# A streaming encoder layer on eight cores: split weight tiles as three fp16 matmuls, more of them, and the helpers' work put in a new order

## The chip, the cores and the metric

One Trainium2 chip, all eight cores. Every core runs the same program on its own 136 of 1088 frames, with all the weights. The metric is the device time of the slowest core in microseconds (us). TensorE is called PE here, VectorE DVE, ScalarE ACT, GpSimd POOL and SyncE SP, as in the profile.

## The reference

One layer in float32 with d_model 1024, d_a = d_b = 512 and d_ff 2816, written with z = h @ w_in:

```
h  = rms_norm(x) * norm1_g
u  = a_val * sigmoid(a_gate)
u  = silu(layer_norm(causal_dwconv31(u) + b_dw_a))
yA = u @ w_a_out
yB = (b_g * causal_dwconv3(c_g * b_val)) @ w_b_out
x += (sigmoid(gA) * yA + sigmoid(gB) * yB) @ w_o
h  = rms_norm(x) * norm2_g
g, v = split(h @ w_up);  x += (silu(causal_dwconv3(g)) * v) @ w_down
y  = rms_norm(x) * final_g
```

Returned are y for both request groups and the last rows that each of the three convolutions has read, as states.

## The kernel before

**Layout.** Channels lie on the 128 partitions, frames in the columns: 168 columns at the start of a core (32 of history), 140 for mixer B and the ConvFFN's gates, 138 from there on. The weights are 944 tiles of 128 x 128. A unit is one block of 128 output channels, that is 4, 8 or 22 tiles that add up in one PSUM bank. PE goes through the units in the order of `unit_tiles()` (lines 76 to 92): gate and value of mixer A (AG, AV), three units for each block of B (BC, BV, BG), the merge gates of B (GB), y_b (YB), the merge gates of A (GA), y_a (YA), w_o (WO), gate and value of each of the 22 blocks f of the ConvFFN (FG, FV), and w_down (DN).

**The weight stream.** The tiles come in 59 chunks of 16 (1 MB). SP issues one after the other into a ring of 8 slots (lines 394 to 401); a slot is free when PE has done the whole units in it and DVE has lowered the split pieces in it. States and y are stored from the same queue behind the last chunk.

**Whole and split units.** A whole unit multiplies in float32, which is two matmul records a tile. A split unit works on pieces of 8 tiles: ACT writes the rounded weights w_hi as fp32r (`split_weights`, line 745), DVE the rest w_lo as fp16, in two halves of 512 columns (line 1030). The activations are split too, and stand side by side, so that one fp32r matmul with twice the columns takes w_hi, and one fp16 matmul takes w_lo with a 16-bit copy (`split_unit`, line 536). The second result lies apart in the bank, ACT copies it out (`copy_rest`) and DVE adds it. Split are 4 of 8 units of GA, all of WO, the values and 8 gates of the blocks from f = 4, and all of DN: 60 pieces.

**The helpers.** Every engine has one queue written out by hand, and semaphores tie them together. Six PSUM banks go round: unit n waits until unit n - 6 was evacuated. Between B's units DVE runs the taps of the 31-tap convolution for three of four channel blocks (line 981), while ACT makes the products of the fourth and POOL adds them (lines 719 and 454). The order of sums of squares, roots (`inverse_root`, `spread_root`) and copies sets when normalised tiles are there. In the ConvFFN the loop over f on DVE (lines 1158 to 1208) takes the gate, multiplies the value, sets the history columns, lowers pieces of a later block and does three taps; ACT rounds pieces three blocks ahead, takes silu and rounds the product; POOL multiplies silu and value, keeps states, makes the low half and the 16-bit copy, and before that normalises h2 (line 461). The first unit of w_down does its first 19 tiles before the last three blocks are there (`early_and_late`).

**The start.** Nine float32 matmuls on ones warm PE up. SP issues the first half of x, a quarter of chunk 0, the second half of x, and the other quarters. The mean of squares is taken behind AV(0), and its root is spread behind AV(1).

## Time and profile before

| what | value |
|---|---|
| runs of the kernel before | 257.39, 257.99 and 241.25 us; median 257.39 |
| profiled execution | 242.8 us; its span on the slowest core 241.2 us |
| spans of the eight cores in it | 235.3 to 241.2 us |
| busy: PE, PE's weight loads, DVE, ACT, POOL | 222.7, 216.9, 190.3, 128.7, 84.9 us |
| DMA queue 1 | 63.50 MB, 87.8% of 16 engines' span |
| chain that ended last | PE 54%, DVE 22%, issue 14%, DMA 3%, ACT 2% |

An engine's busy time is the time in which one of its records lies; consecutive records of one engine overlap a little, so the duration of a record is more than what it adds to a row of its kind. The time of an execution is a little more than the span of its slowest core.

### The profile page before, as it was taken

How to read it: one execution, taken by the hardware profiler on the slowest of the kernel's cores; microseconds unless marked ns; L12 is line 12 of the kernel's file. 1: busy time of each engine (PE TensorE's matmuls, PEld its weight loads, DVE VectorE, ACT ScalarE, POOL GpSimd, SP SyncE). 2: the span in 40 equal slices, each digit the busy share in tenths (PEclk: the TensorE clock that was granted, in tenths of full speed). 3: DMA queues.
4: the chain of work that ended last, by engine and by line, in shares of the span. 5: the costliest groups of instructions: out<-in, count | busy, mean ns of one | idle time of the engine just before them, and what ended most of it. 6: DMA issues, size and time to landing. Idle time of an engine off the chain costs nothing.

```text
span 241.2 us, 6823 instructions; the slowest of 8 cores (235.3 to 241.2 us)
## 1 busy us (share of the span) xinstructions
PE 222.7 (92%) x1924; PEld 216.9 (90%) x1924; DVE 190.3 (79%) x557; ACT 128.7 (53%) x324; POOL 84.9 (35%) x188
## 2 busy tenths in 40 slices
PE   7499999999995999999999999999999979999950
PEld 7499999999995999999999999999999969998940
DVE  1422789999999459888579999999999978993934
ACT  4101105568360259656729766666675669783830
POOL 2004204775000010000065766766776750211421
PEclk9779999999998899999999999999999997999996
DMA  6999999999999899999989999999999999980002
GB/s 153 274 303 329 329 341 317 334 330 314 352 325 338 254 260 330 257 281 312 311 266 273 273 289 341 318 346 318 326 330 308 311 326 266 181 5 4 4 0 94
DMA packets 12228, 64.06 MB, mean 266 GB/s; under 512 B 3488, under 2 KB 3744, under 8 KB 4768
## 3 DMA queue, kind: packets, MB, share of 16 engines
q1 hardware_dynamic: 12048, 63.50, 87.8%
q8 instruction: 16, 0.26, 0.5%
q14 instruction: 20, 0.16, 0.2%
q10 hardware_dynamic: 144, 0.14, 0.2%
HBM read 62.89 MB, written 0.74 MB: 264 GB/s over the span
## 4 chain that ended last, share of the span: by engine, by line
PE 54%; DVE 22%; issue 14%; DMA 3%; ACT 2%; DVEq 1%; another core or an unknown queue 1%; POOL 0%; SPq 0%; ACTq 0%; POOLq 0%
PE banks L531 25%; PE banks L548 19%; PE banks L558 9%; DVE sums L981 6%; DVE w_lo L1035 5%; DMA g_and_x<-x_second 3%; DVE conv_b L988 2%; DVE sums L1194 1%; DVE sums L1190 1%; DVE gate_rs L951 1%; DVE conv_b L985 1%; ACT gate_sig L710 1%; DVE merged L1251 1%; DVE gate_in L948 1%
## 5 line engine op out<-in xcount | busy, mean ns | idle before, releaser
L1035 DVE SCALAR_TENSOR_TENSOR w_lo<-w_ring,w_hi 128x512 f16<-128x512 f32 x120 | 84.5, 743 | 2.7 <-ACT w_hi L751 2.3
L751 ACT ACTIVATE w_hi<-w_ring 128x1024 fp32r<-128x1024 f32 x60 | 60.7, 1045 | 2.7 <-DMA w_ring<-weights 2.7
L548 PE MATMUL banks<-h_parts,w_hi 128*128 128x276 f32 (+1 forms) x304 | 49.0, 302 | 0.0
L531 PE MATMUL banks<-h_norm,w_ring 128*128 128x138 f32 (+1 forms) x384 | 45.7, 282 | 0.0
L531 PEld LDWEIGHTS banks<-h_norm,w_ring 128*128 128x128 f32 x384 | 45.5, 190 | 0.0
L548 PEld LDWEIGHTS banks<-h_parts,w_hi 128*128 128x128 f32 x304 | 41.0, 189 | 0.3
L548 PE MATMUL banks<-act_parts,w_hi 128*128 128x276 f32 x176 | 26.8, 307 | 1.7 <-DVE act_parts L1219 0.9
L436 POOL TENSOR_TENSOR root_col<-mean_col,minus_half 128x2 f32<-128x2 f32 x3 | 2.1, 703 | 72.9 <-DVE mean_col L912 72.9
L548 PEld LDWEIGHTS banks<-act_parts,w_hi 128*128 128x128 f32 x176 | 24.6, 200 | 2.6 <-issue 2.2
L558 PE MATMUL banks<-h,w_lo 128*128 128x138 f16 (+1 forms) x304 | 25.6, 224 | 0.0
L981 DVE SCALAR_TENSOR_TENSOR sums<-u,par,sums 128x148 f32<-128x148 f32 x87 | 24.7, 371 | 0.0
L531 PE MATMUL banks<-h_raw,w_ring 128*128 128x168 f32 x128 | 21.7, 335 | 3.2 <-DVE h_raw L934 3.2
L531 PEld LDWEIGHTS banks<-h_raw,w_ring 128*128 128x128 f32 x128 | 21.1, 213 | 3.4 <-issue 3.4
L531 PE MATMUL banks<-squares,w_ring 128*128 128x140 f32 x160 | 21.1, 285 | 0.0
L871 ACT ACTIVATE f_silu<-f_conv 128x138 f32<-128x138 f32 x22 | 7.0, 319 | 25.7 <-DVE f_conv L1194 25.6
L558 PEld LDWEIGHTS banks<-h,w_lo 128*128 128x128 f16 x304 | 18.3, 97 | 2.6
L531 PEld LDWEIGHTS banks<-squares,w_ring 128*128 128x128 f32 x160 | 19.7, 190 | 0.0
L477 POOL COPY f_state<-f_gate 128x2 f32<-128x2 f32 x44 | 12.9, 324 | 18.0 <-DVE f_gate L1176 18.0
L488 POOL TENSOR_TENSOR f_act<-gated_a,f_silu 128x138 f32<-128x138 f32 x21 | 19.0, 906 | 0.0
L454 POOL TENSOR_TENSOR conv_a<-conv_a,tap_product 128x148 f32<-128x148 f32 x30 | 15.0, 499 | 8.0 <-ACT tap_product L719 4.1
L757 ACT ACTIVATE f_value_rest<-banks 128x138 f32<-128x138 f32 x38 | 10.2, 270 | 11.4 <-PE banks L558 7.2
L531 PE MATMUL banks<-h,w_ring 128*128 128x140 f32 (+1 forms) x128 | 15.7, 282 | 0.0
(127 smaller groups left out, 293.7 us busy)
## 6 DMA issues: line engine op xcount, KB each, us to landing
w_ring<-weights SPq DMA_DIRECT2D x58, 1024.0 KB, 11.3
w_ring<-w_quarters SPq DMA_DIRECT2D x4, 256.0 KB, 7.3
g_and_x<-x_first SPq DMA_DIRECT2D x1, 340.0 KB, 3.0
g_and_x<-x_second SPq DMA_DIRECT2D x1, 336.0 KB, 6.6
par<-params SPq DMA_DIRECT2D x1, 295.0 KB, 10.7
y_t<-merged SPq DMA_DIRECT2D x1, 276.0 KB
y_t<-merged SPq DMA_DIRECT2D x1, 138.0 KB
y_t<-merged ACTq DMA_DIRECT2D x1, 138.0 KB
```

What stands on the lines that cost most here:

```text
L454: pool.tensor_tensor(conv_a[:, c, :], conv_a[:, c, :], product, ALU.add).then_inc(tap_pool, 1)
L477: kept = pool.tensor_copy(f_state[:, f, seg * HF:(seg + 1) * HF], f_gate[:, f % 2, at:at + HF])
L488: pool.tensor_tensor(f_act[:, (f - 1) % 2, :], f_value[:, (f - 1) % 2, :], f_silu[:, (f - 1) % 2, :], ALU.mult).then_inc(act_done, 1)
L531: last = pe.matmul(bank(n, width), w_ring[:, chunk % RING, at * P:(at + 1) * P], rhs(k), start=k == 0, stop=k == UNIT_K[n] - 1)
L548: last = pe.matmul(bank(n, 2 * width), w_hi[:, q % PIECE_RING, at * P:(at + 1) * P], parts(k), start=k == 0, stop=apart and k == UNIT_K[n] ...
L558: last = pe.matmul(bank(n + 1, width) if apart else bank_rest(n, width), w_lo[:, q % PIECE_RING, at * P:(at + 1) * P], low(k), start=apart ...
L751: act.activation(w_hi[:, q % PIECE_RING, :], raw_piece(q), ACT.Copy, scale=SCALE).then_inc(w_hi_done, 1)
L757: act.activation(dst, bank_rest(n, W_OUT), ACT.Copy, scale=scale).then_inc(rest_out, 1)
L871: act.activation(f_silu[:, f % 2, :], f_conv[:, f % 2, :], ACT.Silu).then_inc(silu_done, 1)
L981: dve.scalar_tensor_tensor(out, src, w, so_far, ALU.mult, ALU.add).then_inc(tap_a, 1)
L988: dve.scalar_tensor_tensor(out, shifted(k), weight(k), out, ALU.mult, ALU.add).then_inc(tap, 1)
L1035: split = dve.scalar_tensor_tensor(w_lo[:, q % PIECE_RING, cols], raw_piece(q)[:, cols], SCALE, w_hi[:, q % PIECE_RING, cols].bitcast(F32) ...
```

## The change

All split units become three fp16 matmuls a tile into one sum: rounded weights with rounded activations, rounded weights with low activations, low weights with rounded activations. ACT rounds weights (times 256) and activations to fp16, DVE makes the low half of a piece in one instruction of 1024 columns. The scale is taken back where a bank is read (`unscale`), so the second result, its copy and its addition are gone everywhere. Split are now also AV(2), AG(3) and AV(3), the units of blocks 0 and 1 of B, seven of GA, and from f = 3 all values and all gates but f = 7, 11, 15 and 19: 80 pieces, in a ring of 14.

Around it the queues are rearranged. The second half of x is issued ahead of the first quarter, warm-up is 18 matmuls, the mean of squares comes before AV(0) and the spread inside AG(1). h_norm covers all 168 columns, four tiles on POOL and four on DVE. DVE does two channel blocks of the long convolution, ACT and POOL the other two. In the ConvFFN, h2 is normalised on DVE, the first tap runs on ACT, DVE multiplies value by silu straight from the bank (from f = 3), and POOL keeps only the low half of the product; two pieces are prepared in each step; PE does the gate of f + 1 before the value of f. Four units of w_o and two of w_down share their late tiles. All states are copied into one tile on POOL and stored with one DMA.

```diff
+W_SCALE = 256.0
+H_SCALE = 16.0
+MERGED_SCALE = 4.0
+ACT_SCALE = 4.0
+
+
+SPLIT_B = 2
+SPLIT_MERGE = 7
+SPLIT_FROM = 3
+WHOLE_GATES = (7, 11, 15, 19)
+
+A_UNITS = [AV(2), AG(3), AV(3)]
+B_UNITS = [unit(j) for j in range(SPLIT_B) for unit in (BC, BV, BG)]
+GA_UNITS = [GA(m) for m in range(SPLIT_MERGE)]
+WO_UNITS = [WO(m) for m in range(KD)]
+F_UNITS = sorted([FG(f) for f in range(SPLIT_FROM, KF) if f not in WHOLE_GATES] + [FV(f) for f in range(SPLIT_FROM, KF)])
+DN_UNITS = [DN(m) for m in range(KD)]
...
-PIECE_RING = 7
+PIECE_RING = 14
...
+A_AND_B_BEFORE_LAST_GATE = B_FIRST + 2
+B_AFTER_GATES = B_FIRST + min(6, len(B_UNITS))
+B_BESIDE = [[q for q in range(B_AFTER_GATES + 3 * j, B_AFTER_GATES + 3 * j + 3) if q < GA_FIRST] for j in range(KB)]
+WO_ROUNDED_BESIDE_YA = [[], [4], [], [5], [], [], [], []]
+SHARED_WO = 4
...
+EARLY_BESIDE_WO = [0, 0, 1, 1, 0, 0, 0, 0]
+EARLY_BEFORE_FFN = 1
+EARLY_BESIDE = [2] * KF
+
+F_PIECES = iter(range(F_FIRST, PIECES))
+TAKE = lambda count: list(itertools.islice(F_PIECES, count))
+WO_BESIDE = [TAKE(n) for n in EARLY_BESIDE_WO]
+WO_BESIDE[0].append(WO_FIRST + 6)
+WO_BESIDE[1].append(WO_FIRST + 7)
+SPLIT_BEFORE_FFN = TAKE(EARLY_BEFORE_FFN)
+SPLIT_BESIDE = [TAKE(n) for n in EARLY_BESIDE]
+SPLIT_LAST = list(range(SPLIT_BESIDE[-1][-1] + 1, last_piece(3) + 1))
+SPLIT_DONE = max(SPLIT_BESIDE[-1] + SPLIT_LAST)
+SPLIT_AFTER = [[q for q in range(SPLIT_DONE + 1, PIECES)][3 * m:3 * m + 3] for m in range(KD)]
...
-WARM_UP = 9
+WARM_UP = 18
...
+H_NORM_POOL = 4
+
+TAPS_AHEAD = 8
+TAPS_FIRST = 0
+TAPS_BETWEEN = 0
+TAPS_BEFORE_CV = [0, 0, 5, 9]
+TAPS_BESIDE_YB = 4
+
+CONV_DVE = 2
+
+PRODUCTS = 6
...
+        ahead = [(k, CONV_DVE) for k in range(TAPS_AHEAD)]
+        TAPS_POOL = ahead + [tap for k in range(TAPS_A) for tap in
+                             [(k + TAPS_AHEAD, CONV_DVE)] + [(k, c) for c in range(CONV_DVE + 1, KA)] if tap[0] < TAPS_A]
...
-                sp.dma_start(w_ring[:, 0, 0:quarter], w_quarters[0]).then_inc(w_first[0], 16)
                 sp.dma_start(g1_and_x[:, X_CUT:], x_second).then_inc(x_in[1], 16)
-                for i in range(1, QUARTERS):
+                for i in range(QUARTERS):
...
-                def split_unit(n, width, parts, low, need=None, need_low=None, ks=None, apart=False):
+                def split_unit(n, width, hi, lo, need_hi=None, need_lo=None, ks=None):
...
+                        rounded = w_hi[:, q % PIECE_RING, at * P:(at + 1) * P]
+                        if need_hi:
+                            need_hi(k)
+                        pe.matmul(bank(n, width), rounded, hi(k), start=k == 0, stop=False)
+                        if need_lo:
+                            need_lo(k)
+                        pe.matmul(bank(n, width), rounded, lo(k), start=False, stop=False)
...
+                        last = pe.matmul(bank(n, width), w_lo[:, q % PIECE_RING, at * P:(at + 1) * P], hi(k),
+                                         start=False, stop=k == UNIT_K[n] - 1)
...
+                mean(sum_x, mean_of_d, W_ALL, ADD_X)
                 unit(AV(0), raw, W_ALL)
-                mean(sum_x, mean_of_d, W_ALL, ADD_X)
-                for j in range(1, KA):
-                    unit(AG(j), raw, W_ALL)
-                    unit(AV(j), raw, W_ALL)
-                    if j == 1:
-                        spread_root(ROOT_X, W_ALL)
-                pe.wait_ge(h_norm_done, KD)
+                unit(AG(1), raw, W_ALL, None, range(1))
+                spread_root(ROOT_X, W_ALL)
+                unit(AG(1), raw, W_ALL, None, range(1, KD))
+                unit(AV(1), raw, W_ALL)
+                unit(AG(2), raw, W_ALL)
+                pe.wait_ge(h_norm_done, H_NORM_POOL)
+                pe.wait_ge(h_norm_here, KD - H_NORM_POOL)
+                pe.wait_ge(h_hi_done, KD)
+                pe.wait_ge(h_lo_done, KD)
+                normed_unit(AV(2), 0, W_ALL)
...
+                    for m in range(SHARED_WO):
+                        split_unit(WO(m), W_X2, lambda k: merged_hi[:, k, :], lambda k: merged_lo[:, k, :],
+                                   from_late(merged_hi_done, KD), from_late(merged_lo_done, KD), ks)
...
+                def round_h(k):
+                    if k < H_NORM_POOL:
+                        act.wait_ge(h_norm_done, k + 1)
+                    else:
+                        act.wait_ge(h_norm_here, k - H_NORM_POOL + 1)
+                    act.activation(h_hi[:, k, :], h_norm[:, k, :], ACT.Copy, scale=H_SCALE).then_inc(h_hi_done, 1)
+
+                sigmoid_gate(0)
+                for k in range(H_NORM_POOL, KD):
+                    round_h(k)
+                for k in range(H_NORM_POOL):
+                    round_h(k)
+                round_weights(0)
+                sigmoid_gate(1)
+                round_weights(1)
+                sigmoid_gate(2)
+                for q in range(2, B_FIRST + 1):
...
+                    act.wait_ge(f_gate_done, f + 1)
+                    act.activation(f_conv_acc[f % 2], f_gate[:, f, 0:W_OUT], ACT.Copy,
+                                   scale=col("dw_f", f)).then_inc(tap_first, 1)
+                    pieces = SPLIT_BESIDE[f + 1] if f + 1 < KF else SPLIT_LAST[:1]
+                    for q in pieces[:1]:
+                        round_weights(q)
+                    if f:
+                        act.wait_ge(act_done, f)
+                        act.activation(act_hi[:, f - 1, :], f_act[:, (f - 1) % 2, :], ACT.Copy).then_inc(act_hi_done, 1)
                     if SPLIT_FROM <= f + 1 < KF:
                         gate_out(f + 1)
-                    if f == KF - 1:
-                        round_act(f - 1)
-
-                    act.wait_ge(tap_f, TAPS_F * (f + 1))
-                    if f >= 2:
-                        act.wait_ge(act_done, f - 1)
+                    for q in pieces[1:]:
+                        round_weights(q)
+
+                    act.wait_ge(tap_f, (TAPS_F - 1) * (f + 1))
                     act.activation(f_silu[:, f % 2, :], f_conv[:, f % 2, :], ACT.Silu).then_inc(silu_done, 1)
...
+                def lower_weights(q):
+
+                    dve.wait_ge(w_hi_done, q + 1)
+                    dve.scalar_tensor_tensor(w_lo[:, q % PIECE_RING, :], raw_piece(q), W_SCALE,
+                                             w_hi[:, q % PIECE_RING, :], ALU.mult, ALU.subtract).then_inc(w_lo_done, 1)
...
+                for k in range(H_NORM_POOL, KD):
+                    dve.tensor_tensor(h_norm[:, k, :], h_raw[:, k, :], rs1[:, :], ALU.mult).then_inc(h_norm_here, 1)
+                raw_gate_u(0)
+                for k in range(H_NORM_POOL, KD):
+                    lower_h(k)
+                for k in range(H_NORM_POOL):
+                    lower_h(k)
+                lower_weights(0)
+                raw_gate_u(1)
+                gate_in_of(2)
+                lower_weights(1)
+                dve.wait_ge(gate_done, 3)
+                gated_u(2, gate_sig[:, 0, :], unscale(AV(2)))
+                for q in range(2, A_AND_B_BEFORE_LAST_GATE):
+                    lower_weights(q)
+                dve.wait_ge(*evacuated(AG(3)))
+                gated_u(3, gate_sig[:, 1, :], unscale(AV(3)))
+                for q in range(A_AND_B_BEFORE_LAST_GATE, B_AFTER_GATES):
+                    lower_weights(q)
...
+                        dve.scalar_tensor_tensor(f_act[:, f % 2, :], bank(FV(f), W_OUT), ACT_SCALE * unscale(FV(f)),
+                                                 f_silu[:, f % 2, :], ALU.mult, ALU.mult).then_inc(act_done, 1)
...
+                    pieces = SPLIT_BESIDE[f]
...
+                    for q in pieces[:1]:
+                        lower_weights(q)
                     if f:
                         value(f - 1)
...
+                    acc = f_conv_acc[f % 2]
+                    dve.wait_ge(tap_first, f + 1)
+                    dve.scalar_tensor_tensor(acc, g[:, 1:1 + W_OUT], col("dw_f", KF + f), acc,
+                                             ALU.mult, ALU.add).then_inc(tap_f, 1)
+                    for q in pieces[1:]:
+                        lower_weights(q)
+                    dve.wait_ge(tap_f, 2 * f + 1)
+                    dve.scalar_tensor_tensor(f_conv[:, f % 2, :], g[:, 2:2 + W_OUT], col("dw_f", 2 * KF + f), acc,
+                                             ALU.mult, ALU.add).then_inc(tap_f, 1)
```

## Rows read from the trace of the kernel before

**Rows 1.** The page's first line.
```profile
span 241.2 us, 6823 instructions; the slowest of 8 cores (235.3 to 241.2 us)
```
**Rows 2.** Three stretches: length, busy of PE, PEld, DVE, ACT, POOL; clock, DMA share, GB/s.
```profile
18.00:78.00 60.00, 57.28 (x463) 57.11 (x462) 51.26 (x182) 23.73 (x68) 19.60 (x40) 0.99 1.00 330
...
90.00:139.00 49.00, 48.64 (x435) 47.31 (x434) 41.67 (x134) 33.35 (x91) 12.76 (x29) 1.00 0.98 288
139.00:175.00 36.00, 36.00 (x345) 34.96 (x344) 34.91 (x88) 22.94 (x55) 24.45 (x51) 1.00 0.99 323
```
**Rows 3.** The chain of waits in order of time: start, us, what.
```profile
16.50 4.56 PE banks L531 x32
...
71.48 4.82 DVE w_lo L1035 x8
...
138.72 1.96 PE banks L531 x16
...
205.00 2.85 PE banks L548 x22
207.85 1.38 PE banks L558 x22
```
**Rows 4.** PE in order of time: start, us, line, tiles, [idle before, releaser].
```profile
9.80 6.41 PE L531 MATMUL banks<-h_raw,w_ring 128*128 128x168 f32 x24 [3.21 <-DVE h_raw L934]
...
30.30 3.98 PE L531 MATMUL banks<-h_norm,w_ring 128*128 128x140 f32 x32
...
68.11 5.82 PE L531 MATMUL banks<-q_b,w_ring 128*128 128x138 f32 x48
76.65 3.79 PE L531 MATMUL banks<-q_b,w_ring 128*128 128x138 f32 x16 [2.72 <-DVE merged L1052]
...
115.67 3.30 PE L531 MATMUL banks<-h,w_ring 128*128 128x140 f32 x26
...
122.16 0.48 PE L579 MATMUL sums<-root_diag,ones 128*128 128x140 f32 x2 [0.35 <-DVE root_diag L916]
...
199.08 4.55 PE L548 MATMUL banks<-act_parts,w_hi 128*128 128x276 f32 x22
```
**Rows 5.** The page's groups: busy us, mean ns of one, idle before.
```profile
L558 PEld LDWEIGHTS banks<-h,w_lo 128*128 128x128 f16 x304 | 18.3, 97 | 2.6
```
**Rows 6.** DVE in order of time: two gates of mixer A, then B and taps.
```profile
27.29 0.33 DVE L948 TENSOR_TENSOR gate_in<-banks,rs 128x168 f32<-128x168 f32 x1
...
29.48 0.33 DVE L948 TENSOR_TENSOR gate_in<-banks,rs 128x168 f32<-128x168 f32 x1
...
41.93 0.23 DVE L999 TENSOR_TENSOR cv<-banks,c_gate 128x76 f32<-128x76 f32 x1
...
44.92 5.12 DVE L981 SCALAR_TENSOR_TENSOR sums<-u,par,sums 128x148 f32<-128x148 f32 x18
```
**Rows 7.** POOL in order of time: conv taps, then its subtraction in the ConvFFN.
```profile
45.06 11.41 POOL L454 TENSOR_TENSOR conv_a<-conv_a,tap_product 128x148 f32<-128x148 f32 x18 [0.63 <-ACT tap_product L719]
...
186.09 0.48 POOL L469 TENSOR_TENSOR act_parts<-f_act,act_parts 128x138 fp32r<-128x138 f32 x1
```
**Rows 8.** DVE in order of time: one step of the ConvFFN's loop.
```profile
185.00 0.29 DVE L1152 SCALAR_TENSOR_TENSOR gated_a<-banks,f_value_rest 128x138 f32<-128x138 f32 x1
...
186.15 0.97 DVE L1035 SCALAR_TENSOR_TENSOR w_lo<-w_ring,w_hi 128x512 f16<-128x512 f32 x1
...
187.82 0.30 DVE L1171 TENSOR_TENSOR f_gate<-banks,f_gate_rest 128x140 f32<-128x140 f32 x1
```
**Rows 9.** ACT in order of time: a piece of chunk 17, then a ConvFFN step.
```profile
68.32 1.06 ACT L751 ACTIVATE w_hi<-w_ring 128x1024 fp32r<-128x1024 f32 x1 [0.54 <-DMA w_ring<-weights]
...
147.52 0.32 ACT L871 ACTIVATE f_silu<-f_conv 128x138 f32<-128x138 f32 x1 [2.08 <-DVE f_conv L1194]
...
147.96 2.00 ACT L751 ACTIVATE w_hi<-w_ring 128x1024 fp32r<-128x1024 f32 x2
```
**Rows 10.** DVE in order of time: its last addition from a bank.
```profile
232.40 0.30 DVE L1236 TENSOR_TENSOR gates_b<-banks,f_value_rest 128x138 f32<-128x138 f32 x1 [0.17 <-DVE f_value_rest L1232]
```

More of the change, by code:

```diff
@@ L87, in unit_tiles @@
     out += [("w_o", P * m) for m in range(KD)]
-    for f in range(KF):
-        out += [("w_up", P * f), ("w_up", DF + P * f)]
+    gate, value = lambda f: ("w_up", P * f), lambda f: ("w_up", DF + P * f)
+    out += [gate(0), value(0), gate(1)]
+    for f in range(1, KF - 1):
+        out += [gate(f + 1), value(f)]
+    out += [value(KF - 1)]
     out += [("w_down", P * m) for m in range(KD)]
@@ L704, in _, with sigmoid_gate @@
                 copy_root(ROOT_X, rs1[:, :], W_ALL)
-                for j in range(KA):
+                def sigmoid_gate(j):
                     act.wait_ge(*evacuated(AG(j)))
@@ L737, in _ @@
-                for k in range(KD):
-                    act.activation(h_norm_low[:, k, :], h_norm[:, k, C_X2 - C_CV:], ACT.Copy,
-                                   scale=1 / SCALE).then_inc(h_norm_16, 1)
+                    act.activation(c_gate[:, j % 2, :], bank(BC(j), W_CV), ACT.Copy,
+                                   scale=unscale(BC(j))).then_inc(evacuated(BC(j))[0], 1)
+                    for q in B_BESIDE[j]:
+                        round_weights(q)
+                    conv_a_products(j * per_b, per_b)
@@ L754, in copy_rest, with round_ga @@
-                def copy_rest(n, dst, scale=1.0):
-                    act.wait_ge(unit_done, n + 1)
-                    act.activation(dst, bank_rest(n, W_OUT), ACT.Copy, scale=scale).then_inc(rest_out, 1)
-                late = -(-(len(TAPS_POOL) - (KB - 1) * EARLY) // KD)
+                    act.activation(dst, bank(n, W_X2), ACT.Sigmoid, bias=col("b_gate", b),
+                                   scale=unscale(n)).then_inc(evacuated(n)[0], 1)
+                def round_ga(*pieces):
+                    for q in pieces:
+                        if q < SPLIT_MERGE:
+                            round_weights(GA_FIRST + q)
@@ new lines, in _ @@
+                    if m >= KD - 2:
+                        round_ga(m - (KD - 2))
+                round_ga(2, 3, 4)
+                for c in range(KA):
+                    act.wait_ge(centred_done, c + 1)
+                    act.activation(squares[:, c, 0:W_X2], centred[:, c, :], ACT.Square).then_inc(sq_done, 1)
+                round_ga(5)
+                merge_gate(GA(0), gates_a[:, 0, :], 0)
+                round_ga(6)
+                merge_gate(GA(1), gates_a[:, 1, :], 1)
+                round_ga(7)
@@ new lines, in _ @@
+                merge_gate(GA(2), gates_a[:, 2, :], 2)
+                copy_root(ROOT_LN, rs_ln[:, :], W_X2)
+                merge_gate(GA(3), gates_a[:, 3, :], 3)
+                for c in range(KA):
+                    act.wait_ge(x_hat_done, c + 1)
+                    act.activation(q_sig[:, c, :], x_hat[:, c, :], ACT.Sigmoid, scale=col("ln_a_g", c),
+                                   bias=col("ln_a_b", c)).then_inc(q_sig_done, 1)
+                merge_gate(GA(4), gates_a[:, 4, :], 4)
@@ L981, in conv_a_tap @@
                         dve.scalar_tensor_tensor(out, src, w, so_far, ALU.mult, ALU.add).then_inc(tap_a, 1)
-                def conv3(out, shifted, weight, tap, done):
-                    dve.tensor_scalar(out, shifted(0), weight(0), None, ALU.mult).then_inc(tap, 1)
-                    for k in range(1, 3):
-                        dve.wait_ge(tap, done + k)
-                        dve.scalar_tensor_tensor(out, shifted(k), weight(k), out, ALU.mult, ALU.add).then_inc(tap, 1)
                 dve.wait_ge(pads, 2)
@@ new lines, in _, with lower_ga @@
+                    for q in B_BESIDE[j]:
+                        lower_weights(q)
+                for i in range(at, len(taps) - TAPS_BESIDE_YB):
+                    conv_a_tap(i)
+                def lower_ga(*pieces):
+                    for q in pieces:
+                        if q < SPLIT_MERGE:
+                            lower_weights(GA_FIRST + q)
+                lower_ga(0)
+                for i in range(len(taps) - TAPS_BESIDE_YB, len(taps)):
+                    conv_a_tap(i)
```

681 lines of the change are left out of this document (267 added, 414 removed).

## The prediction

> **What bounds the kernel now.** The span is 241.2 us [rows 1] and the execution took 242.8, so 1.6 lie around it. The runs shown have a median of 257.39 and a lowest of 241.25; the sum goes against the profiled one, 6% under that median, and forecasts a time of that kind.
>
> The table by stretch comes first [rows 2]. From 18 to 78 us PE is busy 57.3 of 60 us and DVE 51.3, and the DMA engines have a share of 1.00 at 330 GB/s. From 139 to 175 PE is busy all 36.0, DVE 34.9, and the DMA share is 0.99 at 323 GB/s. PE is the bound, but two others stand right behind it: what PE is spared counts only as far as DVE and the weight stream follow.
>
> The chain of waits gives the prices [rows 3]. A float32 tile is two matmuls: 1.96 us for 8 tiles of 140 columns, 0.245 each; with 168 columns 4.56/16 = 0.285. A split tile of w_down takes (2.85 + 1.38)/22 = 0.192, and its fp16 pass alone 1.38/22 = 0.0627. Eight half pieces lowered back to back take 4.82 us, 0.60 each.
>
> PE in order of time [rows 4] shows where it loses more than that. Before 9.80 it waits 3.21 us, and 24 matmuls then take 6.41 instead of 24 x 0.1425 = 3.42. Before 76.65 it waits 2.72, and 16 have a record of 3.79 where the chain gives 16 others 1.96. At 199.08, after waiting for the last activations, 22 take 4.55, later ones 2.85. Each stop is paid twice, since PE comes back at about half speed.
>
> **PE's tiles.** A new split tile is three fp16 passes: 3 x 0.0627 = 0.188; with 168 columns 0.225, in proportion. 480 tiles are split now (60 pieces of 8), 640 afterwards. The old ones gain 0.004 to 0.008 each, 3 us in all. Of the others, 24 of mixer A go from 0.285 to 0.225 (1.4 us), 48 of B and 24 of the gates from 0.245 (4.1), and 64 net in the ConvFFN (3.7). PE is relieved of 12 us. That is the smaller half of the change; the rest is the order of the helpers.
>
> That each pass loads its own weights is already so in the row of 0.0627. A load record lasts 0.097 [rows 5], so it must overlap, and it does. The Trainium skill (TensorE: Matmul & The Clock Gate, Back-to-back issue gap) speaks against the change here: for streams of load and matmul at 128 columns it gives about 81 ns a matmul. By that a tile would be 0.243, no better than float32; the trace says 62.7 ns, and it decides.
>
> **DVE's prices.** A start-to-start gap is what counts, since records overlap. 138 columns cost about 0.21 to 0.28 (a loop step below); 512 cost 0.60, so 1024 in one instruction cost 0.60 + 512 x (0.60 - 0.21)/374 = 1.14. Bounds: 0.60, if it ran twice as fast with an fp16 operand (the loop would then be held by the stream, below), and 1.20, two old halves (0.1 a step more). I take 1.14, the slope between two rows. A gate of A costs 29.48 - 27.29 = 2.2, a B group 44.92 - 41.93 = 3.0, a convolution tap 5.02/18 = 0.28 [rows 6]. DVE gets 20 more pieces (23 us) and loses 31 taps of conv A (9), 22 first taps of the FFN (6) and the dependent waits between taps.
>
> **The start.** On SP's queue x_second moves ahead of the first weight quarter: 256 KB, 0.8 us at 330 GB/s, so h_raw is whole at 8.9 instead of just before 9.80; the quarter lands that much later, behind nothing but warm-up. Twice the warm-up keeps PE at work until about 7.3, so I let the first units run at full speed: first unit done at 10.9, sum of squares 11.9, its root 2.5 to 3 behind, rs1 at 15.9. The root's place in PE's order moves up by a unit and a half, too. That head start is then spent. DVE normalises four tiles (1.1), does gate 0 (2.3) and lowers eight tiles (2.0, to 21.5; PE, whose whole queue now waits for them, gets there at 22.0), then piece 0, gate 1 and piece 1 (to 26.3), gate 2 and pieces 2 to 4 (30.7), the last gate (31.6) and pieces 5 to 8 (36.2). The new split units wait for pieces 1 and 2: A ends at 29.1 instead of 30.30.
>
> **B to w_o.** B has 48 tiles of 0.188 and 48 of 0.245, the gates 64 of 0.245: y_b begins at 65.3 instead of 68.11 [rows 4]. Four B groups (12) and 58 taps (16.2) bring DVE from 36.2 to 66.2 with piece 0 of the gates and its waits on B; merges and one piece bring the adding up to 69.6. PE needs it at 71.1, so the stop at 76.65 goes: y_b ends at 73.4 instead of 80.4. What is late next is POOL: it gets 62 taps instead of 31. At 0.63 (18 in 11.41 [rows 7], one channel in a chain) it ends at 71, at the mean record of 0.5 at 67; I take no stall, and 0 to 2.5 us as bounds. Two short stops remain in the gates for the variance and its root (0.9). Seven split gates and one whole give 87.6, y_a 95.3, w_o 64 x 0.188 = 12.0 more: 107.3 instead of 115.67. Four shared late tiles give PE 3.8 us of early work where the last merged tile takes 2. The spread of the root follows 6.5 us behind, as now (122.16), so rs2 is there at 114.0. Gain so far 8.4.
>
> **ConvFFN.** A loop step of DVE is now 187.82 - 185.00 = 2.82 us with one piece [rows 8]. Its first 1.15 (to 186.15) hold value and gate columns, half a piece (0.60) and the first tap (0.28): 0.27 for the former two. The other 1.67 hold a half and two taps, 1.16, and 0.5 of waiting, for one tap on another and beside POOL: the half at 186.15 lasts 0.97 while POOL subtracts [rows 7]. The new step has two pieces (2.28), value and columns (0.27) and two taps (0.56), with a piece between them in place of the wait: 3.1. POOL keeps one subtraction a step, so 0 to 0.3 is added. ACT's step is silu and rounding of act 0.44, two pieces 2.0 [rows 9] and two small ones of 0.2, 2.9. PE's mean step is (15 x 3.0 + 4 x 3.5)/19 = 3.1. A chunk at 330 GB/s takes 3.17. All four are level; I take 3.2. The new waits: ACT waits for DVE's gate columns before the first tap, with a rounding queued behind; DVE waits for that tap behind a whole piece (1.14), which covers it.
>
> In front come eight normalisations on DVE, eight lowerings and a piece (5 us), then steps 0 to 2 with FG(4) on PE held by the bank of value 0: step 3 begins at 129.9. 19 x 3.2 lead to 190.7, and silu, product, high and low half to 192.4; now w_down gets going at 199.08. The stream allows it: chunk 17 landed at 68.3 [rows 9], and chunk 54, which the last step needs, can land at 68.3 + 37 x 3.17 = 185.6.
>
> **w_down and the end.** Two units share 38 early tiles (7.1 us) beside the last steps; 138 remain, 26.0, plus 1.7 for slow matmuls after the waits. DVE has 9 pieces left instead of about 20, all covered. PE ends at 220.1. From DVE's last addition to the end it is 241.2 - 232.4 = 8.8 [rows 10], and a hand-off of 0.1 lies ahead of it. Five state stores on SP become one behind six copies on POOL; SP has no other work between the last chunk and y, which covers them. Sum: 229.0, with 1.6 around it **231 us**. Errors: stages before the ConvFFN -3 to +4 (POOL among them), the step -2 (at the stream's limit) to +4: 224 to 238.
>
> **Rivals.**
> - *POOL is late in front of LayerNorm.* If its taps start late too and cost 0.63, the mean comes 4 us after PE needs it, and PE comes back slow (2): 237. For it: ACT's products and its roundings share one queue. Against: two channels alternate.
> - *DVE's loop takes 3.57*, the durations of the records without their overlap, because the hand-offs to ACT are exposed. 19 x 0.37 = 7, steps 0 to 2 and w_o 3 more: 241, no change. For it: DVE was already at 97%.
> - *The stream is the bound.* From 90 to 139 us it ran at 288 GB/s with a share of 0.98 [rows 2]. If this is all that memory gives beside the busier helpers, a chunk takes 3.64, chunk 54 lands at 203, the loop ends near 209.5: 248. At 273 it is 255. The point from which it decides is 288. Against: in that stretch slots came free late, and 330 was held for 60 us when they came early.
> - *The weight loads bind.* If a pass takes the load record's 0.097, 640 x 3 x 0.034 = 66 us come on top: 297. Against: the row of 22 passes. By the 81 ns of the Trainium skill's page named above it would be 35 us instead.
> - *The change does not reach PE.* Without the stops only 3 us of the old split tiles are sure; it ends like the second case, at 241, and its chance is inside that one's.
>
> **How the numbers follow.** The forecast has 0.60, POOL 0.08, the slow loop 0.18, the stream 0.11, the loads 0.03. Faster by over 2% (under 238, about what a measurement here tells from no change) takes the first two, 0.68; within 2% the third, 0.18; slower 0.14. The likeliest time is 231; from 223 to 246 the range takes in the first three cases and leaves out the last two and some edges.
>
> **What would show it.** Right: the second batch of matmuls at full speed; no PE wait in y_b; w_o ending near 107; fp16 passes 0.063 apart; one lowering record of about 1.2 us; DVE steps near 3.2 with PE waiting a little in the ConvFFN. Wrong: ACT or DVE waiting for w_ring by over 5 us in sum (the stream), a step over 3.5, or PE stopped in front of the mean by POOL's last tap.

## The result and the profile after

The changed kernel takes 0.9865 of the time of the kernel before, interval 0.9824 to 0.9905: 1.35% faster, where 231 against 242.8 us, 5%, was forecast. The gain is clear of zero, but inside the 2% that the prediction counted as no change. In many executions of both kernels some pairs of cores ran at a lower granted clock, so ratios compare undisturbed executions alone, and where stages or cores are compared below, only cores with a mean granted clock of 0.94 or more are meant unless the text says otherwise. Five such executions lie between 236.9 and 240.5 us; the profiled one, 240.51, is the longest of the five, so its slowest core shows the trouble at its worst.

By core the picture is better than by the slowest core. Before, such cores have medians of 236.9 to 237.6 us in four sets of executions (single ones 234.5 to 240.2); afterwards 124 of them have a median of 233.1, but range from 228.7 to 239.0. The time is that of the slowest core, and the wider spread took a part of the gain.

Two groups of the page after, and its first line (columns: out<-in, shapes, count | busy us, mean ns of one | idle before, releaser):

```profile
span 239.0 us, 7791 instructions; the slowest of 8 cores (229.2 to 239.0 us)
...
L928 DVE SCALAR_TENSOR_TENSOR w_lo<-w_ring,w_hi 128x1024 f16<-128x1024 f32 x80 | 97.3, 1229 | 5.2 <-ACT w_hi L710 5.2
L710 ACT ACTIVATE w_hi<-w_ring 128x1024 f16<-128x1024 f32 x80 | 82.5, 1046 | 14.9 <-DMA w_ring<-weights 14.9
```

The 14.9 us at the end of the second group are the sign that the prediction had named as showing it wrong: ACT waiting for w_ring by more than 5 us. 9.2 of them lie in the ConvFFN's loop, 1.8 just in front of it, the rest before 90 us. It could mean that memory was too slow. For the loop the table by stretch of the same core says otherwise (columns as in [rows 2]):

```profile
125.00:142.00 17.00, 14.40 (x200) 14.02 (x200) 16.48 (x34) 12.99 (x25) 3.47 (x3) 1.00 0.93 298
142.00:157.00 15.00, 13.36 (x195) 12.65 (x194) 15.00 (x29) 13.49 (x30) 4.92 (x5) 1.00 0.81 240
157.00:169.00 12.00, 11.73 (x178) 11.52 (x175) 9.95 (x19) 8.20 (x18) 1.63 (x3) 1.00 0.98 317
169.00:183.00 14.00, 12.64 (x184) 12.10 (x185) 13.49 (x27) 12.82 (x27) 2.60 (x4) 1.00 1.00 347
```

From 142 to 157 us the DMA engines have a share of 0.81 and move 240 GB/s; from 169 to 183 they move 347. They were short of transfers, not of rate. Why, the order of time tells (start, us, engine and line, what, count, [idle before, releaser]; the rows of SP are issues of weight transfers, 1 MB each):

```profile
72.94 0.47 PE L560 MATMUL sums<-total,mean_of_a 128*128 128x138 f32 x2 [1.64 <-DVE total L923]
...
77.91 0.47 PE L560 MATMUL sums<-total,mean_of_a 128*128 128x138 f32 x2 [1.17 <-DVE total L923]
...
108.41 1.06 ACT L710 ACTIVATE w_hi<-w_ring 128x1024 f16<-128x1024 f32 x1 [1.82 <-DMA w_ring<-weights]
...
109.57 1.23 DVE L928 SCALAR_TENSOR_TENSOR w_lo<-w_ring,w_hi 128x1024 f16<-128x1024 f32 x1 [2.23 <-ACT w_hi L710]
...
111.94 4.99 PE L527 MATMUL banks<-h,w_ring 128*128 128x140 f32 x26 [2.25 <-ACT h L827]
...
142.27 3.05 SPq L426 DMA_DIRECT2D w_ring<-weights  x4
...
154.51 2.12 PE L527 MATMUL banks<-squares,w_ring 128*128 128x140 f32 x16
...
156.77 1.94 SPq L426 DMA_DIRECT2D w_ring<-weights  x4
...
168.87 2.02 SPq L426 DMA_DIRECT2D w_ring<-weights  x4
...
169.39 0.30 DVE L1170 SCALAR_TENSOR_TENSOR f_act<-banks,f_silu 128x138 f32<-128x138 f32 x1 [1.76 <-ACT f_silu L867]
...
183.37 5.42 SPq L426 DMA_DIRECT2D w_ring<-weights  x7
```

From 142 us on, weights are issued in bursts of four to seven, with nothing between them. Each burst begins when PE has done a gate that was left whole: FG(11) runs from 154.51 to 156.6, the next issue is at 156.77; FG(7), FG(15) and FG(19) stand ahead of the other three in the same way. SP's own waits from 125 to 205 us (us in total, times, longest) say the same thing:

```profile
SPq L423 <- PE banks L527: 49.0, 5, 12.4
...
SPq L425 <- DVE w_lo L928: 1.5, 2, 0.8
```

L423 is the wait for a whole unit that still sits in the slot, L425 that for the lowering of its pieces. The split pieces are lowered ahead of PE and leave their chunk early (counted in the rows of L928 and L552, 6 pieces ahead of what PE has finished at 145 us, 8 at 165 and up to 10 at 195); a whole gate's weights are read by PE itself, from the ring. SP issues in order, so a chunk with a whole gate holds up every transfer behind it until PE gets there, and then the transfers queue up behind each other while ACT is already waiting for the first. The price is paid on DVE, which waits for a silu that stands behind ACT's late rounding, as in the row at 169.39: its steps from 140.3 to 155.8 us take 3.09 each, later ones up to 5.11.

The rows at 108 to 112 us are another stop behind a late chunk, in front of the ConvFFN: ACT's rounding of the first early piece waits for chunk 29, DVE's lowering waits for ACT, DVE's x2 additions are queued behind the lowering, and PE stops for 2.25 us.

### The profile page after: what moved, and what is told of

Same layout as the page of the kernel before. It is cut to its first block, busy times and chain, and to the rows that moved or that the text cites. A ratio compares the mean times of both kernels' runs of the same rounds, so it can differ in the third digit from the quotient of the medians.

```text
span 239.0 us, 7791 instructions; the slowest of 8 cores (229.2 to 239.0 us)
## 1 busy us (share of the span) xinstructions
PE 209.8 (88%) x2582; PEld 204.0 (85%) x2582; DVE 185.4 (78%) x453; ACT 153.7 (64%) x336; POOL 61.9 (26%) x118
## 4 chain that ended last, share of the span: by engine, by line
PE 40%; DMA 20%; DVE 16%; issue 14%; ACT 5%; SPq 2%; DVEq 1%; POOL 0%; ACTq 0%; POOLq 0%
DMA w_ring<-weights 15%; PE banks L527 13%; PE banks L545 9%; PE banks L552 9%; PE banks L548 9%; DMA own<-own_history 5%; DVE sums L1011 4%; DVE w_lo L928 3%; ACT w_hi L710 2%; DVE f_conv L1206 1%; DVE h_norm L978 1%; SPq L418 1%; DVE merged L1070 1%; DVE total L923 1%; ACT h_hi L840 1%
## 5 line engine op out<-in xcount | busy, mean ns | idle before, releaser
L928 DVE SCALAR_TENSOR_TENSOR w_lo<-w_ring,w_hi 128x1024 f16<-128x1024 f32 x80 | 97.3, 1229 | 5.2 <-ACT w_hi L710 5.2
L710 ACT ACTIVATE w_hi<-w_ring 128x1024 f16<-128x1024 f32 x80 | 82.5, 1046 | 14.9 <-DMA w_ring<-weights 14.9
L545 PE MATMUL banks<-h_hi,w_hi 128*128 128x138 f16 (+2 forms) x464 | 63.2, 224 | 8.3 <-ACT w_hi L710 4.1
L548 PE MATMUL banks<-h_lo,w_hi 128*128 128x138 f16 (+2 forms) x464 | 63.1, 224 | 0.2 <-DVE h_lo L1115 0.2
L545 PEld LDWEIGHTS banks<-h_hi,w_hi 128*128 128x128 f16 x464 | 45.3, 98 | 10.9 <-issue 10.7
L548 PEld LDWEIGHTS banks<-h_lo,w_hi 128*128 128x128 f16 x464 | 45.3, 98 | 0.6 <-issue 0.3
L552 PE MATMUL banks<-h_hi,w_lo 128*128 128x138 f16 (+2 forms) x464 | 38.4, 224 | 0.6 <-DVE w_lo L928 0.6
L552 PEld LDWEIGHTS banks<-h_hi,w_lo 128*128 128x128 f16 x464 | 30.5, 98 | 1.0 <-issue 1.0
L545 PE MATMUL banks<-act_hi,w_hi 128*128 128x138 f16 x176 | 24.3, 231 | 2.2 <-ACT act_hi L860 1.1
L548 PE MATMUL banks<-act_lo,w_hi 128*128 128x138 f16 x176 | 24.2, 231 | 1.9 <-POOL act_lo L489 1.6
```

Source lines behind the costliest of these rows:

```text
L545: pe.matmul(bank(n, width), rounded, hi(k), start=k == 0, stop=False)
L548: pe.matmul(bank(n, width), rounded, lo(k), start=False, stop=False)
L552: last = pe.matmul(bank(n, width), w_lo[:, q % PIECE_RING, at * P:(at + 1) * P], hi(k), start=False, stop=k == UNIT_K[n] - 1)
L710: act.activation(w_hi[:, q % PIECE_RING, :], raw_piece(q), ACT.Copy, scale=W_SCALE).then_inc(w_hi_done, 1)
L928: dve.scalar_tensor_tensor(w_lo[:, q % PIECE_RING, :], raw_piece(q), W_SCALE, w_hi[:, q % PIECE_RING, :], ALU.mult, ALU.subtract).then_inc ...
```

## The experiments

All are edits of the changed kernel. "Cores" gives the number of undisturbed ones, their median span and range; "executions" an undisturbed whole time or ratio against the kernel before.

| kernel | cores: number, median (range) us | executions |
|---|---|---|
| before | four sets, 236.9 to 237.6 (234.5 to 240.2) | 238.85 to 241.87 us |
| changed | 124, 233.1 (228.7 to 239.0) | 0.9865 [0.9824, 0.9905] |
| e1, no whole gates | 24, 227.6 (225.9 to 228.8) | 229.64 against 239.51 us |
| e3, lead no longer grows | 30, 226.1 (223.2 to 228.6) | 229.43 against 239.51 us |
| e9, lead two pieces lower | 22, 228.3 (226.0 to 229.6) | - |
| e5, ring of 7 | 38, 240.6 (233.1 to 247.6) | 1.0278 [1.0124, 1.0433] |
| e6, no whole gates, ring of 7 | 40, 229.4 (226.0 to 232.3) | 0.9684 [0.9557, 0.9812] |
| e4, as e3, ring of 9 | 14, 225.5 (223.3 to 228.2) | - |
| e2, no early pieces, made up in the loop | 32, 234.8 (230.9 to 238.7) | - |
| e8, as e1, no early pieces | 30, 227.8 (226.0 to 228.8) | - |
| e10, as e1, sums a unit later | 32, 227.1 (225.3 to 229.7) | 230.95 against 238.85 to 241.42 us |
| e7, as e1, one piece in four steps | 26, 226.8 (225.3 to 232.1) | 229.37 against 239.95 to 241.87 us |
| e11, as e4, sums a unit later | 40, 224.7 (222.6 to 228.1) | 0.9522 [0.9461, 0.9583] |
| e12, e7, e10 and the ring of 9 | 40, 226.4 (224.5 to 230.4) | 230.21 against 239.95 to 241.87 us |

Two lengths are read from each trace: "rs2" is the start of the first multiplication by rs2 in front of the loop, "the loop" lasts from there to DVE's last act_lo. The changed kernel has rs2 at 116.5 to 121.0 by core (121.0 on the slowest) and a loop of 78.2 to 82.7 us. Up to rs2 the changed kernel, e1, e3 and e7 have the same instructions in the same order on PE, DVE, ACT and POOL, so a difference in rs2 among these four comes from the execution and not from the edit.

### e1: no whole gates

```diff
-WHOLE_GATES = (7, 11, 15, 19)
+WHOLE_GATES = ()
```

> All ConvFFN gates from f=3 on are split; the four whole f32 gates are gone. Theory S (slots): a whole gate's weights stay in their ring slot until TensorE reaches the gate, while the split pieces in front of and behind it were lowered up to 13 pieces earlier; SyncE issues in order, so transfers stop for 10 to 13 us and then come in bursts of 4 to 6. Without whole gates SyncE's waits follow VectorE's lowering alone: ScalarE's wait for w_ring in this stage, 14.9 us, falls under 5 us, and the stretch from rs2 (120.9) to the end of act_lo (203.5) shortens from 82.6 to about 78.5 us; ratio to the kernel before about 0.970. TensorE loses 4 x (2.12 - 1.46) = 2.6 us of work as well. Theory R (memory rate): the chunks cannot land faster than they do; waits stay near 15 us and the ratio near 0.985. Theory V (VectorE is the bound): four lowerings more, 4 x 1.14 = 4.6 us, land in the loop; ratio 1.00 or above.

One execution took 229.64 us against 239.51, 0.959. The loop is 76.5 us on all eight cores of its profile, at granted clocks of 0.86 to 0.87, and on all cores of e6, e8 and e10, which have no whole gates either, at clocks up to 0.995. ACT's wait for w_ring is gone from the loop on every core, and on core 3 from the whole span:

```profile
L710 ACT ACTIVATE w_hi<-w_ring 128x1024 f16<-128x1024 f32 x84 | 86.0, 1043 | 0.1
```

The same bytes come in some 9 us less than in the changed kernel (236.9 to 240.5), so the memory rate was not what made the loop long; the loop has two lowerings a step as before, and the four that are added, behind it, cost nothing that shows, so DVE's work was not either. The edit also spares PE 2.6 us by its expectation, but e3 gains as much with the whole gates still there. SP now waits for lowerings alone; on core 4 of e8 from 125 to 205 us:

```profile
SPq L425 <- DVE w_lo L928: 56.9, 21, 3.5
```

The loop lost 6 us to the ring on the slowest core, not the 4 that theory S gave it. The rest of the gain stands in front of it: at these clocks e1's own rs2 can't be compared, but in e7, which runs the same instructions up to there, it is 116.0 to 117.2.

### e3: the lead no longer grows

```diff
-EARLY_BESIDE = [2] * KF
+EARLY_BESIDE = [1 if f in (6, 10, 14, 18) else 2 for f in range(KF)]
```

> One piece instead of two is lowered beside four of the gate steps (6, 10, 14, 18), so that the lead of the lowering over TensorE does not grow by one at each whole gate; whole gates stay. Theory S: with the lead at 9 pieces or so instead of up to 13, a slot comes free about two steps (6 us) earlier against its use; ScalarE's wait for w_ring falls from 14.9 to under 6 us, rs2 to end of act_lo from 82.6 to about 79; ratio about 0.972. Theory R (memory rate): no change, 0.985. If VectorE's lowerings are what bounds, the four moved behind the loop give back up to 4.6 us in the loop and the gain is seen without any change of the waits.

229.43 us against 239.51. The whole gates are still there, and SP still waits 40.5 us for PE from 125 to 200 us, but the chunks now land before ACT needs them: on core 2 ACT's wait falls to 3.3 us, none of it in the loop, and the table by stretch shows a stream that is no longer starved:

```profile
L710 ACT ACTIVATE w_hi<-w_ring 128x1024 f16<-128x1024 f32 x80 | 82.1, 1044 | 3.4 <-DMA w_ring<-weights 3.3
```

```profile
142.00:157.00 15.00, 14.97 (x232) 14.79 (x230) 14.77 (x31) 13.53 (x31) 3.94 (x6) 1.00 1.00 303
157.00:169.00 12.00, 12.00 (x186) 11.98 (x184) 11.88 (x25) 10.72 (x25) 3.37 (x4) 1.00 1.00 332
169.00:183.00 14.00, 14.00 (x219) 13.98 (x217) 13.88 (x30) 12.71 (x29) 4.12 (x5) 1.00 1.01 338
```

PE is busy all the time from 157 to 183. The loop is 73.7 to 76.3 us. It mixes two things, though: a shorter lead, and four lowerings less for DVE in the loop. The next run keeps them apart.

### e9: the lead two pieces lower, two lowerings in every step

```diff
-EARLY_BESIDE_WO = [0, 0, 1, 1, 0, 0, 0, 0]
+EARLY_BESIDE_WO = [0] * 8
```

> The changed kernel, whole gates and all, without the two ConvFFN pieces beside w_o, and they are not made up for in the loop: the lowering is two pieces less far ahead at every step, at most 11 instead of 13, and each step still lowers two. Theory S: a chunk has 3.1 us more to land after its slot comes free, so ScalarE's waits for w_ring fall to about half (3 to 7 us instead of 5.5 to 14.9 by core), rs2 to end of act_lo is 77 to 79.5 us instead of 78.1 to 82.6, and undisturbed cores stand at 229 to 230.5 us against 233.1 of the changed kernel; ratio about 0.970. Rival (the gain of one piece in four steps came from VectorE, not from the lead): VectorE does the same work in each step of the loop here, so the waits and the loop stay as they are, and only rs2 is up to 1 us earlier; 232 us, 0.98.

A median of 228.3 us by core, under what was expected. On the two undisturbed cores of the profile the loop is 76.5 and 77.6 us, ACT's wait 2.7 and 1.7; core 7:

```profile
L710 ACT ACTIVATE w_hi<-w_ring 128x1024 f16<-128x1024 f32 x80 | 82.1, 1044 | 2.9 <-DMA w_ring<-weights 2.7
```

DVE's steps in the loop are those of the changed kernel. So it is the lead: lowering two pieces less far ahead is worth 4.8 us on the median core, most of it in the loop (rs2 is at 116.3 and 118.1 on these two). DVE's two lowerings less in front of rs2 can have a part in the rest.

### e5 and e6: a ring of 7

```diff
-RING = 8
+RING = 7
```

> The changed kernel with a ring of 7 chunks instead of 8, nothing else. Theory S (slots freed late): a chunk less in flight takes one ConvFFN step, 3.1 us, from the time that every transfer behind a whole gate has, so ScalarE's waits for w_ring grow from 5.5 to 14.9 us (by core) to 20 us or more and the stretch from rs2 to the end of act_lo from 78 to 82.5 us to 88 or more; ratio 1.01 or above. Theory R (memory rate): the same bytes at the same rate, within 1 us of the changed kernel (0.985).

> No whole gates (all split from f=3 on) and a ring of 7. If it is the whole gates that make slots scarce, a ring of 7 costs far less here than in the run with them: rs2 to end of act_lo 77 to 80 us against 76.5 with 8 slots, ratio 0.965 to 0.975. If 7 slots cost as much here (5 us or more, ratio 0.98 or above), the whole gates are only one of the things that use the ring up, and any lead of 9 pieces needs 8 slots.

With whole gates one slot less costs 4% on top: 1.0278, loops of 83.5 to 89.7 us on the undisturbed cores, and ACT waits 8.1 to 22.0. Core 6 (ACT's group, its table row, SP's waits):

```profile
L710 ACT ACTIVATE w_hi<-w_ring 128x1024 f16<-128x1024 f32 x80 | 82.3, 1045 | 22.0 <-DMA w_ring<-weights 22.0
```

```profile
142.00:157.00 15.00, 13.07 (x187) 12.10 (x185) 12.65 (x25) 11.01 (x24) 3.28 (x4) 1.00 0.92 277
```

```profile
SPq L423 <- PE banks L527: 129.4, 23, 14.3
```

Without them it costs 1.8 us on the median core (229.4 against 227.6), and the loop stays at 76.5; the loss lies in front, where rs2 comes at 117.4 to 120.4. Whole gates and slots act together, as theory S has it.

### e4: a ninth slot

```diff
-EARLY_BESIDE = [2] * KF
+EARLY_BESIDE = [1 if f in (6, 10, 14, 18) else 2 for f in range(KF)]
-RING = 8
+RING = 9
-PIECE_RING = 14
+PIECE_RING = 12
```

> As the run before (one piece beside the four gate steps), and the ring has 9 slots of a chunk instead of 8, at 12 buffers of pieces instead of 14 (the same space). Theory S: one chunk more in flight, 3.1 us more for every landing from the first chunk on; ScalarE's wait for w_ring under 3 us in the ConvFFN, and the wait for chunk 29 beside w_o (landed at 108.3, its slot freed at 97.5 when the second half of y_a was done) gone, since its slot is then that of chunk 20, freed some 4 us earlier: mean of x2 at 113 instead of 116.8; ratio about 0.960. Theory R: no change against the run before.

ACT's wait is 0 to 2.6 us on every core, none of it in the loop (at granted clocks of 0.87 to 0.91), but the median is only 0.6 us under that of e3. With the lead cut, eight slots were nearly enough. The expected ratio of 0.960 stays without an answer of its own, as no execution of e4 can be compared as a whole.

### e2 and e8: no early pieces

e8 has the edit of e9 and no whole gates; e2 has that of e9 and makes up for the two pieces:

```diff
-EARLY_BESIDE_WO = [0, 0, 1, 1, 0, 0, 0, 0]
-EARLY_BEFORE_FFN = 1
+EARLY_BESIDE_WO = [0] * 8
+EARLY_BEFORE_FFN = 3
```

> No ConvFFN piece is rounded or lowered beside w_o (two were); all three early pieces come behind the last w_o unit. Theory Q (queued behind a late chunk): ScalarE's wait for chunk 29 at 108.41 kept VectorE's lowering, the x2 sums and the mean behind it; without it the mean of x2, at 116.8 now, comes at 111 to 112 and rs2 at about 115.5 instead of 120.9. The end follows if the weights do: ratio about 0.970 (4 us) if the ring keeps up, about 0.980 if the slots then bind more (S). Rival: the wait only moves, as the first ConvFFN step needs the same pieces, and the mean comes at 115 or later; ratio 0.985.

> No whole gates, and the two ConvFFN pieces that were lowered beside w_o are not lowered there; the lead of the lowering stays two pieces lower all the way (in the earlier run without early pieces the two came into the loop's first step, 2 x 1.14 = 2.3 us of VectorE, and the loop was 81.6 to 84.9 us long). Theory Q (queued behind a late chunk): rs2 at 116.5 on every core instead of 116.5 to 121.0, and with the loop at 76.5 this is 1 to 3 us off the slowest core; ratio 0.950. Rival: chunk 29 is on time once the ring runs even, or VectorE's lowerings are needed sooner than they come: same as without whole gates alone, 0.959, or worse with ScalarE's or TensorE's waits for pieces in the loop.

In e2 no core shows ACT waiting for chunk 29 in front of the loop: rs2 is at 116.4 to 116.9 on all undisturbed cores. But the loop is 81.6 to 84.9 us, since two lowerings now stand in its first step and the lead is as long as ever, and the median core is 1.7 us slower than in the changed kernel. Whether the edit moved rs2 is not shown. In e8 rs2 is at 116.3 to 117.3, but with the early pieces it is at 116.0 to 117.2 in e7 and at 116.6 to 117.5 in e3, whose instructions up to there are those of the changed kernel. What differed was the transfer: on the slowest core of the changed kernel chunk 29 was issued at 97.5 and landed 10.8 us later, on core 4 of e7 it was issued at 96.0 and landed 7.7 us later. So the late rs2 of the profiled execution belongs in part to that execution; why its chunks came later stays open. What e8 does show is the new bound (core 4, columns as above):

```profile
140.00:160.00 20.00, 19.57 (x323) 19.32 (x321) 20.00 (x39) 18.54 (x40) 7.14 (x7) 1.00 1.00 331
160.00:192.00 32.00, 29.63 (x486) 29.23 (x484) 31.35 (x63) 28.69 (x60) 11.80 (x13) 1.00 1.00 333
```

DVE is busy 51.35 of 52 us, and the stream runs at 331 to 333 GB/s beside it.

### e10: LayerNorm's sums a unit later

```diff
-MEAN_AT_YB, VAR_AT, SPREAD_AT = 6, 1, 3
+MEAN_AT_YB, VAR_AT, SPREAD_AT = 7, 2, 4
```

> No whole gates, and TensorE takes the LayerNorm's mean, variance and spread one unit later (before y_b 7, GA 2 and GA 4 instead of 6, 1 and 3). TensorE stood 1.64, 1.17 and 0.43 us before them (72.94, 77.91, 81.70). If these stops are TensorE's own loss, y_a ends 2 us earlier (95.5 instead of 97.4) and the ratio is about 0.952. Rival: VectorE's chain (total, centred, squares, x_hat, q_a) sets the start of y_a, the mean comes no earlier to VectorE than now but later, so y_a begins later by up to 1.5 us: ratio 0.96 to 0.965.

PE's stop for the mean, 1.27 to 1.29 us in e8, shrinks to nothing on core 6 and to 0.36 on core 7:

```profile
72.77 0.47 PE L560 MATMUL sums<-total,mean_of_a 128*128 128x138 f32 x2
```

```profile
71.92 0.47 PE L560 MATMUL sums<-total,mean_of_a 128*128 128x138 f32 x2 [0.36 <-DVE total L923]
```

On these two cores DVE adds w_o's first result at 100.8 and 100.1, in e8, which keeps the old places, at 100.9 to 101.7. On core 6, where ACT finds its chunks, rs2 comes at 115.8; on core 7 ACT waits 2.1 us for a chunk beside w_o, and rs2 is at 117.1. The median is 0.5 us better than e1's. y_a ends at 95.8 and 94.9, against 96.0 to 96.7 in e8: about 1 us earlier, where 2 were expected. So PE's stops were partly its own loss, and a late chunk can take the gain back.

### e7: one piece in four steps

```diff
-WHOLE_GATES = (7, 11, 15, 19)
+WHOLE_GATES = ()
-EARLY_BESIDE = [2] * KF
+EARLY_BESIDE = [1 if f in (8, 12, 16, 20) else 2 for f in range(KF)]
```

> No whole gates, and one piece instead of two beside the gate steps 8, 12, 16 and 20. Without whole gates VectorE had no idle time from 140 to 192 (51.35 busy of 52, steps of 3.09 us) and TensorE 49.20 of 52. Theory V (VectorE now bounds the loop): four lowerings moved behind it take up to 4 x 1.14 = 4.6 us from rs2 to the end of act_lo, until TensorE is the bound: 72.5 to 74 us instead of 76.5, and w_down, which needs six pieces for its first two units and finds five, may give back 1 us; undisturbed cores at 224 to 226 instead of 227.6 us, ratio 0.945 to 0.955. Rival: TensorE's order of gates and values waits for pieces at once when the lead is 5 instead of 9; no gain, 0.96.

The loop is 73.8 us on every core, 2.7 less than in e1. DVE's start of each step says why it is not 4.6 (core 4; the second step has one piece):

```profile
147.87 0.16 DVE L1185 COPY_PREDICATED f_gate<-own,par 128x4 f32<-128x4 int32 x1
...
150.09 0.34 DVE L1185 COPY_PREDICATED f_gate<-own,par 128x4 f32<-128x4 int32 x1
...
153.37 0.15 DVE L1185 COPY_PREDICATED f_gate<-own,par 128x4 f32<-128x4 int32 x1
...
156.46 0.15 DVE L1185 COPY_PREDICATED f_gate<-own,par 128x4 f32<-128x4 int32 x1
```

A step is 3.09 us; the one with a single piece takes 2.22, and the next 3.28. A lowering less is worth 6.18 - 5.50 = 0.68, not 1.14, because the piece had covered the wait of one tap for the other. Four times 0.68 are the 2.7. The median core gains only 0.8 us: w_down now finds four pieces fewer that are done, and from the end of the loop to its last act_lo matmul it takes 26.1 us on most cores, against 24.1 to 24.3 in e8.

### e11 and e12: what beats both kernels

e11 is e4 and the edit of e10; e12 is e7 with the edit of e10, RING = 9 and PIECE_RING = 12.

> The changed kernel with its whole gates, one piece at the steps 6, 10, 14, 18, 9 slots and 12 piece buffers, and the three LayerNorm sums one unit later on TensorE. With 8 slots the later sums let w_o begin 1 us earlier but rs2 stayed at 116.5 to 117, because ScalarE then stood 1.3 to 2.1 us longer for chunk 29. With the ninth slot that wait should be gone and the microsecond be kept: rs2 at 115 to 115.5, undisturbed cores at 224 to 225 instead of 225.5 us, ratio about 0.950. Rival: something else sets rs2 (the x2 sums on VectorE); 225.5 and 0.955.

> All that helped together: no whole gates, one piece at steps 8, 12, 16, 20, 9 slots with 12 piece buffers, LayerNorm sums one unit later. If the parts add up: rs2 at 115 to 115.5, loop 72.5 to 74 us, undisturbed cores at 222.5 to 224.5 us, ratio 0.94 to 0.945. If TensorE is the bound in the loop for either form, or a lead of 5 is too short, it is no better than the best of the others, 0.95 to 0.955.

e11 is the fastest kernel here: 0.9522 [0.9461, 0.9583], and rs2 comes at 115.2 to 117.5. It keeps the whole gates. On its fastest core, 3, ACT waits 0.7 us for w_ring:

```profile
L710 ACT ACTIVATE w_hi<-w_ring 128x1024 f16<-128x1024 f32 x80 | 82.0, 1044 | 1.1 <-DMA w_ring<-weights 0.7 <-PE banks L527 0.2
```

Those 0.7 us are the wait for chunk 29, which the ninth slot was expected to end; by core it is 0.5 to 1.2. The slot did free the issue, at 90.6 us on core 3 against 96.0 on core 4 of e7, but the chunk landed at 104.1 against 103.7. From 20 us until then the DMA engines have a share of 0.98 or more on both cores, at 322 to 337 GB/s: here it is the stream's rate that sets the landing, and not the slot.

e12 does not add the parts up. Its loop is the same 73.7 to 73.8 us as e11's (both have four steps with one piece), and it pays for the short lead at w_down as e7 does (26.0 to 26.1 us, 24.1 to 25.6 in e11).

## Why the prediction was wrong

**The step that failed** is "The stream allows it: chunk 17 landed at 68.3 [rows 9], and chunk 54, which the last step needs, can land at 68.3 + 37 x 3.17 = 185.6." It counted chunks at a rate and took every slot as free when its turn came. Chunk 17 did land at 69.1 on the slowest core. But of the 58 transfers the last seven, 54 among them, were not issued before 183.37; 54 was issued at 184.3 and landed at 198.4, 12.8 us after its forecast. In the loop rate was not short: e1 and e3 bring the same weights in time, e1 without the whole gates and e3 with a shorter lead, and e9 most of them. The rival "the stream is the bound" had the right symptom and the wrong cause: it put it down to memory's 288 GB/s, and the remark against it, that "in that stretch slots came free late", was the mechanism that came true, in another stretch. The code had both halves of it: the changed PIECE_RING of 14 and the wait at L423. The rival of DVE's slow loop, "241, no change", had nearly the time that came, but by another mechanism: steps that are not starved take 3.09 us and not 3.57.

**The sum, term by term.** Against a forecast span of 229.0 the slowest core has 239.0: rs2 comes at 121.0 instead of 114.0 (+7.0), the loop takes 82.5 instead of 78.4 (+4.1), and the rest 35.5 instead of 36.6 (-1.1). On the median core the first two are +3.8 and +2.7. The loop's part is the ring's: with the slots cured it is 76.5, less than forecast. Of the 7.0 in front, 2.1 are there when y_a ends; the others are the rows at 108 to 112 us and a sum that was too short, since e7 has rs2 at 116.0 to 117.2 and not at 114.0. e8's undisturbed cores stand at 227.5 to 228.4, and e1 as a whole at 229.64 against the forecast 231: there a late rs2 is made up for by a loop 1.9 us and an end about 2 us under their forecasts, which is luck in part.

**PE's tiles: right.** fp16 passes start 0.060 us apart (16 from 156.47 to 157.37), each with its own weights. The 81 ns of the Trainium skill (TensorE: Matmul & The Clock Gate, Back-to-back issue gap) don't hold in this trace either.

**DVE's price of a lowering: right.** The record is 1.23 us, start to start 1.14 (147.94 to 149.08 in e7), a loop step that does not wait 3.09 where 3.1 to 3.2 was forecast. What it is worth to take one out was not asked, and is 0.68.

**The start: right in kind.** rs1 is there at 16.4 on this core and 15.3 to 15.9 on the others (15.9 forecast). But A's end came at 30.28 instead of 29.1: PE stopped 0.90, 0.75 and 0.63 us for low halves and pieces.

**"The stop at 76.65 goes": missed.** POOL, which was weighed as the danger, is not what PE waits for. The rows at 72.94 and 77.91 name DVE's sums: they were forecast for 69.6 and were through at 72.8, with two lowerings between taps and merges. 1.64 and 1.17 us, and 0.43 for the root, instead of 0.9 in all: y_a ends at 97.4, not 95.3.

**The wait beside w_o: not counted.** The early piece's own price was there, but not what is queued behind ACT's wait for its chunk. It is 1.8 us of waiting on the slowest core and then PE's 2.25, paid twice; on four of eight cores ACT does not wait there. It is not the whole gates' doing: e3 has them, and rs2 at 116.6 to 117.5. How much of it the slots cause and how much the stream's rate stays open; a ring of 7 has ACT waiting 1.4 to 2.2 us there on four of six undisturbed cores in e6, and a ring of 9 still 0.5 to 1.2 in e11.

**w_down and the end: right.** 27.4 us where 27.7 was forecast, and 8.1 from there to the end instead of 8.9.

## What to carry to other kernels

A ring of buffers has to be counted in slots as well as in bytes per second: write down, for each transfer, which reader lets go of its slot last, and when, and look whether an in-order queue stands behind that. Data that one path takes early and another late should not share a ring, or the early path's lead must be kept short: here a longer lead made the stream later, and two pieces less of it were worth 4.8 us. Where the time is that of the slowest of several cores, forecast that core: the median core ended 4 us behind the forecast, the slowest 10.

## What the runs showed of the hardware

- Not every stop of PE is paid twice, as the prediction had it. After 1.64 us at 72.94 the next 15 matmuls took 1.93 us, and the granted clock was 1.00 from 65 to 97; after 2.15 us at 131.14 it was 1.00 too, from 130 to 140. After 2.25 us at 111.94 the next 26 took 4.99, and the clock was 0.80 from 110 to 115 us and 0.86 from 115 to 120, so that stretch lay partly on the lower level of 1.2 GHz; core 1 did not stop there and took 3.32 for the same 26.
- One core's weights came at 347 GB/s from 169 to 183 us, with all helpers at work and seven other cores running the same program, and at 361 in one slice of 6 us. The Trainium skill (HBM Reference, Specifications (TRN2)) gives about 358 GB/s for each core of a pair; this trace comes up to that, and the 288 of [rows 2] is no limit.
- Eight cores that run one program on equal amounts of data ended 229.2 to 239.0 us after their start while the ring was short of slots, and 225.9 to 227.8 in e7. Over all undisturbed cores it is 228.7 to 239.0 against 225.3 to 232.1: most of the spread went with the stalls.
